# A depthwise convolution of 31 taps on TensorE: products of 64 x 64 at four places instead of 32 x 32 at sixteen

**Trace summary.** One profiled execution on the slowest core, in us unless ns is written; L12 is line 12 of the kernel. 1 busy time (PEld: TensorE's weight loads), 2 busy tenths in 40 slices (PEclk: granted clock), 3 DMA queues, 4 the chain that ended last, 5 costly groups with the idle time before them and its releaser, 6 DMA issues.

```text
span 2347.7 us, 37960 instructions; the slowest of 8 cores (2343.3 to 2347.7 us)
## 1 busy us (share of the span) xinstructions
PE 2303.2 (98%) x12656; PEld 1080.6 (46%) x12656; DVE 1605.0 (68%) x2520; ACT 862.0 (37%) x1747; POOL 514.6 (22%) x555
## 2 busy tenths in 40 slices
PE   6999999999999999999999999999999999999998
PEld 2444444444444444444444444444444444444445
DVE  4686647899768655699957764769996876443224
ACT  3645544121334554412043554431225345322112
POOL 0233342000123335000013333300023333320000
PEclk9999999999999999999999999999999999999999
DMA  6524386343654357543464435843335534455333
GB/s 159 77 43 80 55 182 137 74 82 57 117 113 81 56 106 176 108 82 72 70 130 94 68 68 116 181 89 73 61 59 113 97 82 82 81 138 98 70 62 97
DMA packets 52429, 222.19 MB, mean 95 GB/s; under 512 B 5136, under 2 KB 7440, under 8 KB 41616
## 3 DMA queue, kind: packets, MB, share of 16 engines
q0 software_dynamic: 26640, 163.59, 41.0%
q1 hardware_dynamic: 25600, 56.18, 7.8%
HBM read 366.55 MB, written 16.78 MB: 163 GB/s over the span
## 4 chain that ended last, share of the span: by engine, by line
PE 92%; DVE 3%; issue 2%; DMA 1%; ACT 1%; POOL 0%; SPq 0%; DVEq 0%; ACTq 0%; POOLq 0%
PE psum L421 91%; DVE arena L1168 2%; DMA arena<-win 1%; PE psum L556 1%; DVE arena L1165 1%; DMA arena<-x 0%; ACT L389 0%; POOL arena L1804 0%; DVE arena L1356 0%; ACT arena L807 0%; DVE arena L1396 0%; ACT arena L940 0%; DVE arena L1451 0%; ACT arena L812 0%; ACT arena L858 0%
## 5 line engine op out<-in xcount | busy, mean ns | idle before, releaser
L421 PE MATMUL psum<-arena 128*128 128x512 bf16 (+4 forms) x12280 | 2292.6, 365 | 37.4 <-ACT arena L807 14.3
L421 PEld LDWEIGHTS psum<-arena 128*128 128x128 bf16 (+2 forms) x12280 | 1057.3, 98 | 1245.6 <-issue 119.7
L1168 DVE SCALAR_TENSOR_TENSOR arena<-arena 128x1024 f32<-128x1024 bf16 (+4 forms) x656 | 644.1, 1025 | 45.4 <-ACT arena L858 17.0
L795 ACT ACTIVATE arena<-psum 128x512 f32<-128x512 f32 (+1 forms) x536 | 318.9, 598 | 874.4 <-PE psum L421 824.2
L1804 POOL TENSOR_TENSOR arena<-arena 128x512 bf16<-128x512 f32 (+3 forms) x356 | 407.3, 1147 | 805.4 <-DVE arena L1168 534.2
L1168 DVE SCALAR_TENSOR_TENSOR arena<-arena,psum 128x512 f32<-128x512 f32 (+1 forms) x288 | 197.5, 687 | 334.3 <-PE psum L421 296.8
L1165 DVE TENSOR_TENSOR arena<-psum,arena 128x512 bf16<-128x512 f32 (+1 forms) x288 | 196.8, 693 | 171.4 <-PE psum L421 141.9
L1165 DVE TENSOR_TENSOR arena<-arena 128x4 f32<-128x4 f32 (+5 forms) x305 | 159.2, 528 | 47.1 <-ACT arena L913 14.2
L807 ACT ACTIVATE arena<-arena 128x512 bf16<-128x512 f32 (+2 forms) x196 | 116.5, 617 | 199.2 <-DVE arena L1165 108.3
L1797 POOL DMA_DIRECT2D arena<-wgu x44 | 23.3, 529 | 557.6 <-PE psum L421 557.6
L940 ACT ACTIVATE arena<-psum,arena 128x192 bf16<-128x192 f32 (+2 forms) x256 | 103.2, 419 | 32.9 <-DVE arena L1165 32.8
(11 more groups left out here) (58 smaller groups left out, 420.8 us busy)
## 6 DMA issues: line engine op xcount, KB each, us to landing
arena<-wgu POOLq DMA_DIRECT2D x44, 1024.0 KB, 9.1
arena<-win POOLq DMA_DIRECT2D x48, 768.0 KB, 9.2
arena<-win POOLq DMA_DIRECT2D x26, 1024.0 KB, 13.4
arena<-wdn POOLq DMA_DIRECT2D x32, 704.0 KB, 7.7
arena<-wbr POOLq DMA_DIRECT2D x16, 768.0 KB, 12.7
arena<-x SPq DMA_DIRECT2D x16, 512.0 KB, 14.6
arena<-wout POOLq DMA_DIRECT2D x8, 1024.0 KB, 17.2
xmid<-arena SPq DMA_DIRECT2D x16, 512.0 KB, 4.5
```

The costliest lines, as they stand in the source:

```text
L421: return nc.tensor.matmul(out, lhsT=lhs, rhs=rhs, start=start, stop=stop)
L795: r = nc.scalar.activation(out=out, in_=i, func=func, scale=scale)
L1168: return nc.vector.scalar_tensor_tensor(out=out, in0=a, scalar=s, in1=b, op0=op0, op1=op1)
```

**Timings so far.**

| | before |
|---|---|
| time, median of 3 runs | 2339.53 us |
| the profiled execution's own time | 2348.75 us |
| its span, slowest core (core 5) | 2347.7 us |
| TensorE (PE) busy | 2303.2 us, 98% |
| VectorE (DVE) busy | 1605.0 us, 68% |
| ScalarE (ACT) busy | 862.0 us, 37% |
| GpSimd (POOL) busy | 514.6 us, 22% |
| chain that ended last | PE 92%, DVE 3%, issue 2%, DMA 1%, ACT 1% |
| granted clock of TensorE, 8 cores | 0.993 to 0.995 |

**Computes.**

```python
def causal_depthwise_conv(x, w):
    # x: (B, S, C), w: (K, C); out[t] = sum_k w[k] * x[t - (K-1) + k]
    ...

def conformer_conv(z, w_dw, b_dw, ln_g, ln_b):
    # z: (B, S, 2*CV_WIDTH) pointwise projection output
    a, gate = jnp.split(z, 2, axis=-1)
    y = a * jax.nn.sigmoid(gate)                       # GLU
    y = causal_depthwise_conv(y, w_dw) + b_dw          # depthwise conv, width 31
    y = layernorm(y, ln_g, ln_b)                       # channel normalisation
    return jax.nn.silu(y)                              # swish
```

**Patch.** The array is cut into 4 places of 64 rows by 64 columns. A tap takes 8 products (4 chunks of channels, 2 row groups) instead of 16. The host's order of the channels follows, the diagonals are 64 wide instead of 32, two of the four move into another piece of memory, and VectorE builds each behind the gated product of the same chunk. The saved history takes 8 copies instead of 16, and the small identity matrix goes.

```diff
--- before.py
+++ after.py
@@ -21,7 +21,7 @@
 
 
 SM_NMIX, SM_NFFN, SM_SGG, SM_SGB, SM_CVB, SM_CVG, SM_CVLB, SM_SINK, SM_SCW, SM_CVW, SM_N = 0, 8, 16, 20, 24, 28, 32, 36, 44, 56, 180
-C_ID, C_M01, C_NF, C_ROT, C_HOT, C_BAND, C_I32, C_CW0, C_N = 0, 128, 256, 264, 392, 456, 648, 680, 804
+C_ID, C_M01, C_NF, C_ROT, C_HOT, C_BAND, C_CW0, C_N = 0, 128, 256, 264, 392, 456, 648, 772
 
 
 FIRST = (1, 3, 0)
@@ -121,8 +121,7 @@
     rotm = np.zeros((128, 128), f)
     rotm[rot_i, m_i] = 1.0
     consts[:, C_ROT:C_ROT + 128] = rotm
-    consts[:, C_I32:C_I32 + 32] = np.arange(128)[:, None] % 32 == np.arange(32)[None, :]
-    turned = np.arange(512).reshape(4, 4, 32).transpose(1, 0, 2).reshape(4, 128)
+    turned = np.arange(512).reshape(2, 2, 2, 64).transpose(0, 2, 1, 3).reshape(4, 128)
     consts[:, C_CW0:C_CW0 + 124] = inp["cv_w"][0][:, turned].transpose(2, 1, 0).reshape(128, 124)
     wcf = np.concatenate([_rows(inp["w_in"][0][:, list(1024 + turned[c]) + list(1536 + turned[c])]).reshape(128, -1) for c in range(4)], axis=1)
     pos = np.arange(S, dtype=f)
@@ -275,8 +274,7 @@
     PT = [fixed([6, 128], BF16, MG + 6144 + r * 1536) for r in range(4)]
     VP = [fixed([9, 128], BF16, MG + 12288 + r * 2304) for r in range(2)]
     ROPE = [[fixed([HT], F32, o + i * 4096) for i in range(2)] for o in (XCUR, R1 + 8192)]
-    diag = [fixed([31, 32], BF16, MG + i * 1984) for i in range(4)]
-    ident32 = fixed([32], BF16)
+    diag = [fixed([31, 64], BF16, (MG, XCUR + 24576)[i // 2] + i % 2 * 3968) for i in range(4)]
     V = fixed([9, 128], BF16)
     YC = room(4 * HT * 2)
     yC = fixed([4, HT], BF16, YC)
@@ -455,10 +453,11 @@
                 pe.wait_ge(*evicted.at(("glu", 0, 3, b)))
             for k in ks:
                 for c in range(4):
-                    for i in range(4):
-                        rows, out = slice(32 * i, 32 * i + 32), slice(32 * c, 32 * c + 32)
+                    for r in range(2):
+                        i = c // 2 * 2 + r
+                        rows, out = slice(64 * r, 64 * r + 64), slice(c % 2 * 64, c % 2 * 64 + 64)
                         m = mm(banks[4 + i][out, :], diag[c][rows, k, :], yglu[rows, c, b * NB + k:b * NB + k + NB], k == 0, k == 30)
-                        if k == 30 and c == 3:
+                        if k == 30 and c % 2:
                             m.then_inc(*products.up(("conv", i, b)))
 
         def short(H, c, b):
@@ -1237,8 +1236,8 @@
 
         def diagonal(c):
 
-            idb = ident32.rearrange("p (o t) -> p o t", o=1).to_broadcast([128, 31, 32])
-            cw = cstage[:, C_CW0 + c * 31:C_CW0 + (c + 1) * 31].rearrange("p (k o) -> p k o", o=1).to_broadcast([128, 31, 32])
+            idb = hotb.rearrange("p (o t) -> p o t", o=1).to_broadcast([128, 31, 64])
+            cw = cstage[:, C_CW0 + c * 31:C_CW0 + (c + 1) * 31].rearrange("p (k o) -> p k o", o=1).to_broadcast([128, 31, 64])
             tt(diag[c], idb, cw, ALU.mult).then_inc(*conv.up(("diag", c)))
 
         def tap(H, c, k):
@@ -1273,8 +1272,9 @@
                 nc.vector.tensor_copy(out=yhist, in_=yglu[:, :, HT:HT + 30]).then_inc(*conv.up(("saved", H)))
                 return
             for c in range(4):
-                for i in range(4):
-                    m = nc.vector.tensor_copy(out=yhist[32 * c:32 * c + 32, i, :], in_=yglu[32 * i:32 * i + 32, c, HT:HT + 30])
+                q = c % 2 * 64
+                for r in range(2):
+                    m = nc.vector.tensor_copy(out=yhist[q:q + 64, c // 2 * 2 + r, :], in_=yglu[64 * r:64 * r + 64, c, HT:HT + 30])
             m.then_inc(*conv.up(("saved", H)))
 
         def short_in(H, c, b):
@@ -1586,8 +1586,7 @@
         dve.wait_ge(*landing("small0").at(0))
         nc.vector.tensor_scalar(out=nsinks[0], in0=smalls[0][:, SM_SINK:SM_SINK + 8], scalar1=-1.0, scalar2=None, op0=ALU.mult).then_inc(*consts_made.up("sinks"))
         dve.wait_ge(*landing("consts").at(0))
-        nc.vector.tensor_copy(out=identb, in_=cstage[:, C_ID:C_ID + 128])
-        nc.vector.tensor_copy(out=ident32, in_=cstage[:, C_I32:C_I32 + 32]).then_inc(*consts_made.up("ident"))
+        nc.vector.tensor_copy(out=identb, in_=cstage[:, C_ID:C_ID + 128]).then_inc(*consts_made.up("ident"))
         nc.vector.tensor_copy(out=rotb, in_=cstage[:, C_ROT:C_ROT + 128])
         nc.vector.tensor_copy(out=hotb, in_=cstage[:, C_HOT:C_HOT + 64])
         nc.vector.tensor_copy(out=bandb, in_=cstage[:, C_BAND:C_BAND + 192]).then_inc(*consts_made.up("band"))
@@ -1595,15 +1594,11 @@
         nc.vector.tensor_copy(out=m01b, in_=cstage[:, C_M01:C_M01 + 128]).then_inc(*consts_made.up("m01"))
         dve.wait_ge(*landing("small1").at(0))
         nc.vector.tensor_scalar(out=nsinks[1], in0=smalls[1][:, SM_SINK:SM_SINK + 8], scalar1=-1.0, scalar2=None, op0=ALU.mult)
-        own(consts_made, "ident")
+        own(consts_made, "band")
         normalise(0, 0)
-        diagonal(0)
-        diagonal(1)
-        glu(0, 0, 0)
-        diagonal(2)
-        diagonal(3)
-        for c in range(1, 4):
+        for c in range(4):
             glu(0, c, 0)
+            diagonal(c)
         short_in(0, 0, 0)
         short_out(0, 0, 0)
         layer_consts(0)
```

**Outcome.** The edit hardly moved the run time (+0.22%).

The changed kernel takes 2345.48 us (median of 14 runs), the kernel before 2339.61 us (median of 14). In some executions of either kernel the cores of one die ran at a lower granted clock and took some per cent longer, which lifts the medians a little; the comparison leaves those executions out. Its ratio is 1.0022, with a 95% interval of 1.0014 to 1.003: 5.1 us more, between 3.3 and 7.0. The profiled execution of the changed kernel took 2344.59 us, its span 2343.6 us. That is less than the profiled execution of before (2348.75 us), because that one had dips of the granted clock in the middle of the kernel (down to 0.89 from 350 to 400 us on core 0; mean 0.993 to 0.995 on its cores, against 0.997 to 0.999 here).

The account below looks back on a forecast made before the run. TensorE bounds the first pass's wide convolution, with the array becoming its limit: 26.4 - 23.7 = 2.7 us more, all on the path, and nothing from VectorE, gives 2342.2 us, 8 times in 10 between 2338.5 and 2347.

Parts of the forecast that it names:

- VectorE's larger diagonals: First pass, before the convolution: each diagonal takes about 2.3 us, inside VectorE's 2.77 us wait for TensorE, costing nothing.
- Idle time for instructions: Wide convolution on TensorE: 7.1 us over 992 products, read as instructions coming too slowly; halving them removes all of it.
- Two rounds of four: Wide convolution: eight products per tap at four places take two rounds, 426 ns; 62 taps take 26.4 us.
- The rival: Convolution: places stay closed until drained, 377 ns per product; 124 rounds take 46.7 us, kernel 2362.5 us; no separate chance.
- the size of the stretch before: Convolution before the change: 62 taps, 992 products, taken as 23.7 us in all.
- three windows: Convolution before the change: profile stretches of about 4.9, 7.2 and 12.4 us, less some 0.8 us of neighbouring work.
- The eight copies less: History copies on VectorE: eight instead of sixteen save about 1.5 us, off the path.
- The chances: Whole kernel: faster by over 0.2% 0.1, within 0.2% 0.66, slower by over 0.2% 0.24.

**Why the prediction was right or wrong.**

The prediction said: the convolution at the start of the kernel is on TensorE's path; halving the number of products takes away all the idle time in which TensorE waits for instructions; but four places need two rounds of 213 ns for each tap, so that the array itself becomes the limit and the stretch grows by 2.7 us; VectorE's larger diagonals cost nothing; 2342.2 us, from 2338.5 to 2347, most likely within 0.2%. Measured: a ratio of 1.0022 (1.0014 to 1.003), 5.1 us more, which is 2344.7 us on the kernel before. The range held it. The direction and the mechanism were right; the size of the loss was forecast at about half.

- **The main cause.** The changed kernel is slower because its convolution now goes by the array: 62 taps of two rounds of four products, 124 rounds of 216 ns, 26.7 us, where before the same taps took about 22.1 us, 992 products at 15.6 ns and 6.6 us of idle time for instructions. With 8 of the 62 taps left out, the two stretches that hold them fell by 3.45 us, 216 ns for each of 16 rounds, and the kernel came from 1.0022 to 1.0009 of the time before.
- **Idle time for instructions: right.** TensorE's idle time that nothing in the trace released was 6.57 us in the first 110 us, as the mean of eight cores, and is 0.12 us after. That it was the supply of instructions shows in the kernel before with half the columns in 29 of 31 taps: on a core of the die with the higher clock 128 products took 1.44 us instead of 2.00, the next group still started 3.45 to 4.55 us after the one before, and the convolution got no shorter.
- **Two rounds of four: right.** 53 ns for each product, as forecast. With half the columns in 29 of 31 taps the changed kernel's round lost 109 of its 216 ns, so it goes by columns. The rival, by which a place stays closed for the 377 ns that a product lasts, asked for 46.7 us in the 124 rounds; they took 26.7.
- **The step that failed: the size of the stretch before.** It was read as 23.7 us, by three windows of the profile less 0.8 us guessed for their edges. The products and their idle time add up to 22.6 us on the profiled core (15.5 and 7.1), and that core had more idle time than the mean of eight, 6.6 us, which gives 22.1. The round was a little short too, 213 ns against 216, so 26.4 instead of 26.7 us. With both the growth is 4.6 us, not 2.7. Measured between instructions of ScalarE that start just before and just behind the pieces of the convolution, on all eight cores, it is 4.9.
- **VectorE: right.** A diagonal took 2.22 us, and 0.62 us of waiting for TensorE was left behind each. With the large diagonals alone in the kernel before, TensorE waited for VectorE for 0.2 us on one of eight cores, which the kernel before has on two, and the ratio was 1.0007 (0.9998 to 1.0017). From just before the first convolution to the first uses of the second it took 0.8 us longer there, with 0.9 us more idle time for instructions, whose reason stays open. The eight copies less saved 1.43 us of VectorE's time; no run took them alone, but in the changed kernel TensorE waited for VectorE nowhere from 30 to 110 us.
- **The chances.** Within 0.2% had 0.66 and slower by more 0.24. The measured 0.22% lies just beyond that bound, and its interval covers both. With the stretch sized rightly the forecast would have been 2344 us and the two chances about even.

The granted clock does not explain the loss: over the convolution it was 1.00 after on all cores, and before on seven of eight; the eighth had 0.86 from 77.8 to 90 us and took 10.93 us for the second block, against 10.46 in the mean, which makes before look longer, not shorter.

**What to carry to other kernels.**

When small products on parts of the array leave TensorE idle with no releaser, work out both limits before choosing the size of the places: instructions (products times their arrival, here 3.5 to 4 us for 128 products with their weight loads) and array (rounds of products times columns). Going from 16 places to 4 halved the first and doubled the rounds. For each block of 31 taps that is, as an estimate from 213 ns a round, from 6.6 to 13.2 us on the array; the 13.2 were measured as 13.4, and before, with all its idle time, a block took about 11.0. The new limit was higher than the old time. Size such a stretch by counting instructions and idle time, or by marks that another engine leaves, on all cores; the three windows cut by eye were off by 1.1 us on a difference of 4.9.

**What the runs showed of the hardware.**

- Instructions of TensorE arrive in pieces. In the kernel before, the idle times with no releaser stand 128 products apart (each with its weight load, so 256 instructions), and it is 3.45 to 4.00 us from the start of one such group to the start of the next, although a group is issued in 2.00 us. With half the columns in 29 of 31 taps a group was issued in 1.44 us (core 4, from 53.58 us), and the starts stayed 3.45 to 4.01 us apart, but for one case of 4.55. On core 5 of the kernel before two such groups start at 84.65 and 88.38 us, and between 81 and 89 us the instruction queue moved two packets, at about 82.3 and 85.6; which engine they were for the trace does not say. The change removed 496 products and 496 loads, and the instruction queue moved 4 packets and 0.06 MB less. By the Trainium skill, "Runtime: NRT & Kernel Launch", section "Instruction fetch mechanics", an engine's instructions come in blocks of 16 KiB, 256 instructions; the spacing and the 4 packets agree. The same section says that fetching is hidden since instructions are issued more slowly than they come; here it isn't, with 6.6 us of idle time in the mean.
- Sixteen places of 32 by 32 and four of 64 by 64 do run side by side: 15.6 and 53 ns from product to product, against 213 ns for one, of which a sixteenth is 13.3 and a quarter 53. By the Trainium skill, "TensorEngine Tiling (Array Packing)", section "Tiling Modes", these are 16 and 4 independent tiles; the traces agree.
- With less work on the array the granted clock was lower. In the kernel before with half the columns in 29 of 31 taps, taps 14 to 30 on core 4 ran with TensorE busy for 3.77 of 7.80 us, and the granted clock was 0.87 there and 0.90 in the projections that follow, which took 23.8 us instead of 21.2. By stretch of that kernel (start:end and length in us, then busy us and instructions of TensorE's products, its weight loads, VectorE, ScalarE and GpSimd, the granted clock, the DMA share and GB/s):

```profile
50.40:58.20 7.80, 3.77 (x274) 2.60 (x275) 4.99 (x8) 2.87 (x4) 0.00 (x0) 0.87 0.01 4
58.20:81.70 23.50, 23.45 (x185) 10.40 (x185) 7.06 (x13) 11.48 (x18) 6.01 (x7) 0.90 0.65 95
81.70:93.80 12.10, 6.05 (x432) 4.73 (x415) 10.21 (x29) 5.46 (x7) 0.00 (x0) 0.72 0.22 39
```

A mean between the two levels, 1.2 and 2.4 GHz, says that part of each stretch ran at the lower one. On cores 5 to 7 of the same execution the clock was 0.84 to 0.90 from 50.4 to 57.4 us, and the execution that took 2344.23 us had a mean of 0.993 to 0.996 on its eight cores, against 0.996 to 0.999 in the kernel before timed alongside. The kernel before, busy for 4.62 of 7.20 us from 50.6 to 57.8 on core 4, kept 1.00 there and in what followed; but its core 1, busy for 4.07 of those 7.20 us and with 1.00 in them, had 0.86 from 77.8 to 90. So the loss of some 4 us in the kernel with half the columns goes with the lower clock; that it is all of it was not tested.
